# Differential attention in a trunk layer: components joined by the ratio of their sums, rotated and plain places scaled on different engines, another pair left unfilled

## The diff under test

In `merged`, the first component is no longer divided by its sum: the second is multiplied by lambda's factor times the ratio of the sums and added in one pass per query tile, and the norm's epsilon is multiplied by the first sum squared. `scaled` treats only places 16 to 63 of each 64; `turned` rotates raw values of places 0 to 15 and scales them by the factor, which it now also computes (`factor` is gone). `filler` leaves the third of every five pairs unfilled instead of the fifth.

```diff
@@ filler
-        if g == 3 or r % 5 == 4:
+        if g == 3 or r % 5 == 2:
             return None
-        n = r // 5 * 4 + r % 5
+        n = r // 5 * 4 + (0, 1, 0, 2, 3)[r % 5]
@@ copy_raw
             e.wait_ge(k.sem("d_qk"), G - 1)
+            e.wait_ge(k.sem("d_n"), G - 1)
@@ scaled
+        raw = self.RAW[G % 2].rearrange("p (g d) -> p g d", g=8)[:, :, 16:64]
+        out = self.QKb[G % 2].rearrange("p (g d) -> p g d", g=8)[:, :, 16:64]
+        tmp = raw[:, 4:8, :]
         e.wait_ge(k.sem("d_f"), G + 1)
         e.wait_ge(k.sem("d_c"), G + 1)
-        e.tensor_tensor(raw.rearrange("p (g d) -> p g d", g=8), raw.rearrange("p (g d) -> p g d", g=8),
-                        s.to_broadcast([128, 8, 64]), ALU.mult)
         if G >= 2:
             e.wait_ge(k.sem(f"d_t{G % 2}"), 16 * (G // 2))
-        gain = bass.AP(k.gdqk[:, 0:1].tensor, 0, [[128, 128], [64, 2], [0, 4], [1, 64]])
+        e.tensor_tensor(tmp, tmp, s[:, 4:8].to_broadcast([128, 4, 48]), ALU.mult)
+        e.tensor_tensor(out[:, 0:4, :], raw[:, 0:4, :], s[:, 0:4].to_broadcast([128, 4, 48]), ALU.mult)
         e.drain()
-        e.tensor_tensor(self.QKb[G % 2].rearrange("p (a b d) -> p a b d", a=2, b=4),
-                        raw.rearrange("p (a b d) -> p a b d", a=2, b=4), gain, ALU.mult).then_inc(k.sem("d_n"), 1)
+        e.tensor_tensor(out[:, 4:8, :], tmp, mid_bcast(k.gdqk[:, 80:128], 4), ALU.mult).then_inc(k.sem("d_n"), 1)
@@ merged
+        z = self.ACC[:, :, 128].rearrange("p (q r) -> p q r", r=2)
         e.drain()
-        e.reciprocal(self.rz, self.ACC[:, :, 128])
-        e.drain()
-        A2 = self.ACC.rearrange("p (q r) c -> p q r c", r=2)
-        rz2 = self.rz.rearrange("p (q r) -> p q r", r=2)
-        e.tensor_scalar(self.lr, rz2[:, :, 1], k.small[:, 0:1], None, ALU.mult)
+        e.reciprocal(self.rz, z[:, :, 1])
         if bl > 0:
             e.wait_ge(k.sem("x_o"), bl)
-        e.tensor_tensor(self.T0, A2[:, :, 0, 0:128], rz2[:, :, 0].to_broadcast([128, 4, 128]), ALU.mult)
+        e.scalar_tensor_tensor(self.ez, z[:, :, 0], 128.0 * EPS, z[:, :, 0], ALU.mult, ALU.mult)
         e.drain()
-        e.tensor_tensor(self.T1, A2[:, :, 1, 0:128], self.lr.to_broadcast([128, 4, 128]), ALU.mult)
+        e.scalar_tensor_tensor(self.lr, self.rz, k.small[:, 0:1], z[:, :, 0], ALU.mult, ALU.mult)
         e.drain()
-        e.tensor_tensor(self.T0, self.T0, self.T1, ALU.add).then_inc(k.sem("x_a"), 1)
+        for qt in range(4):
+            e.scalar_tensor_tensor(self.T0[:, qt, :], self.ACC[:, 2 * qt + 1, 0:128], self.lr[:, qt:qt + 1],
+                                   self.ACC[:, 2 * qt, 0:128], ALU.mult, ALU.add)
+        e.drain().then_inc(k.sem("x_a"), 1)
@@ turned
-        e.wait_ge(k.sem("d_n"), G + 1)
+        e.wait_ge(k.sem("d_c"), G + 1)
+        if G > 0:
+            e.wait_ge(k.sem("d_qk"), G)
...
+        e.wait_ge(k.sem("d_f0"), G + 1)
+        e.tensor_tensor(s, s, k.half[:, 0:8], ALU.pow).then_inc(k.sem("d_f"), 1)
         e.wait_ge(k.sem("d_rb"), G + 1)
-        e.tensor_tensor(self.QKb[G % 2].rearrange("p (g d) -> p g d", g=8)[:, :, 0:16], self.RA, self.RB, ALU.add
-                        ).then_inc(k.sem("d_qk"), 1)
+        e.tensor_tensor(self.RA, self.RA, self.RB, ALU.add).then_inc(k.sem("d_ra"), 1)
+        e.wait_ge(k.sem("d_ra"), G + 1)
+        e.wait_ge(k.sem("d_f"), G + 1)
+        if G >= 2:
+            e.wait_ge(k.sem(f"d_t{G % 2}"), 16 * (G // 2))
+        e.tensor_tensor(self.QKb[G % 2].rearrange("p (g d) -> p g d", g=8)[:, :, 0:16], self.RA,
+                        s.to_broadcast([128, 8, 16]), ALU.mult).then_inc(k.sem("d_qk"), 1)
@@ norm_block
-        e.tensor_scalar(self.sd, self.sd, 1.0 / 128.0, EPS, ALU.mult, ALU.add).then_inc(k.sem("x_f0"), 1)
+        e.tensor_tensor(self.sd, self.sd, self.ez, ALU.add).then_inc(k.sem("x_f0"), 1)
@@ pool (attention; the retention output stage likewise)
             if f and not f[2]:
-                self.factor(e, f[0], f[1])
-            elif f:
                 self.turned(e, f[0], f[1])
@@ turn
         e.wait_ge(k.sem("d_qk"), G + 1)
+        e.wait_ge(k.sem("d_n"), G + 1)
```

More of the change, by code:

```diff
@@ L1022, in pool @@
                 for n in range(4 * (d - 3), 4 * (d - 3) + 4):
-                    if 0 <= n - 2 < NT:
-                        diff.turned(e, 0, n - 2)
                     if 0 <= n - 1 < NT:
-                        diff.factor(e, 0, n - 1)
+                        diff.turned(e, 0, n - 1)
     def sp(self, e):
@@ L1070, in dve @@
         e.wait_ge(k.sem("dt_sub"), 16)
-        e.tensor_scalar(self.SUBG, self.SUBG, 0.8, None, ALU.mult)
+        e.tensor_scalar(self.SUBG, self.SUBG, 0.8 * math.sqrt(128.0), None, ALU.mult)
     def act(self, e):
@@ L1089, in dve_gains @@
         e.drain().then_inc(k.sem("dt_ab"), 1)
+        e.tensor_tensor(k.gdqk[:, 80:128], k.gdqk[:, 16:64], k.gdqk[:, 80:128], ALU.mult)
 class Diff:
@@ L1112, in __init__ @@
         self.ss8 = [k.small[:, 16 + 8 * i:24 + 8 * i] for i in range(2)]
-        self.rz, self.lr = k.small[:, 32:40], k.small[:, 40:44]
+        self.rz, self.ez, self.lr = k.small[:, 32:36], k.small[:, 36:40], k.small[:, 40:44]
         self.sd = k.small[:, 44:48]
@@ L1278, in scaled @@
         s = self.ss8[G % 2]
-        raw = self.RAW[G % 2]
+        raw = self.RAW[G % 2].rearrange("p (g d) -> p g d", g=8)[:, :, 16:64]
+        out = self.QKb[G % 2].rearrange("p (g d) -> p g d", g=8)[:, :, 16:64]
+        tmp = raw[:, 4:8, :]
         e.wait_ge(k.sem("d_f"), G + 1)
         e.wait_ge(k.sem("d_c"), G + 1)
-        e.tensor_tensor(raw.rearrange("p (g d) -> p g d", g=8), raw.rearrange("p (g d) -> p g d", g=8),
-                        s.to_broadcast([128, 8, 64]), ALU.mult)
         if G >= 2:
             e.wait_ge(k.sem(f"d_t{G % 2}"), 16 * (G // 2))
-        gain = bass.AP(k.gdqk[:, 0:1].tensor, 0, [[128, 128], [64, 2], [0, 4], [1, 64]])
+        e.tensor_tensor(tmp, tmp, s[:, 4:8].to_broadcast([128, 4, 48]), ALU.mult)
+        e.tensor_tensor(out[:, 0:4, :], raw[:, 0:4, :], s[:, 0:4].to_broadcast([128, 4, 48]), ALU.mult)
         e.drain()
-        e.tensor_tensor(self.QKb[G % 2].rearrange("p (a b d) -> p a b d", a=2, b=4),
-                        raw.rearrange("p (a b d) -> p a b d", a=2, b=4), gain, ALU.mult).then_inc(k.sem("d_n"), 1)
+        e.tensor_tensor(out[:, 4:8, :], tmp, mid_bcast(k.gdqk[:, 80:128], 4), ALU.mult).then_inc(k.sem("d_n"), 1)
     def keep_v(self, e, g, t):
@@ L1376, in dve, with turned @@
         self.outs(e, 31)
-    def factor(self, e, g, t):
+    def turned(self, e, g, t):
         k, G = self.k, g * 16 + t
         s = self.ss8[G % 2]
[L1381 to L1386, removed]
         raw = self.RAW[G % 2].rearrange("p (a b d) -> p a b d", a=2, b=4)
```

## What the kernel has to compute

```python
dq = _rope_partial(_rms(dq.reshape(B, S, 8, 2, 64), diff_q_norm), d_cos, d_sin)   # first 16 of 64 rotated
dk = _rope_partial(_rms(dk.reshape(B, S, 8, 2, 64), diff_k_norm), d_cos, d_sin)
# per block of queries, chunk-causal:
p = softmax(where(mask, q @ k.T / 8, -inf))          # per component r = 0, 1
a = p[:, :, 0] - lam * p[:, :, 1]
do = a @ v
do = _rms(do, diff_subln) * (1.0 - lam_init)         # rms over 128, eps 1e-6, lam_init 0.2
diff_out = do @ diff_w_o
```

## The kernel as it stood

| what | us |
|---|---|
| time, median of 3 runs (2535.16 to 2545.45) | 2538.35 |
| profiled execution, its own time | 2538.68 |
| its span in the trace (cores 2508.1 to 2536.6) | 2536.6 |
| TensorE busy | 2311.8 (91%) |
| VectorE busy | 1230.2 (48%) |
| ScalarE busy | 872.9 (34%) |
| GpSimd busy | 564.7 (22%) |
| attention stage, 1159 to 1661 us of the span | 502 |
| in it TensorE busy | 403.1 |
| in it VectorE, ScalarE, GpSimd busy | 316.5, 319.6, 240.1 |
| in it granted TensorE clock, four quarters | 0.93, 0.95, 0.97, 0.93 |

### One profiled run, no edit

The page is one execution under the profiler, slowest core; times in us unless marked ns, Lnnn a source line. Parts: engine busy times, 40 slices in busy tenths (PEclk is TensorE's granted clock), DMA queues, the critical chain, the costliest instruction groups (busy, mean ns, idle before and its releaser), DMA issues.

```text
span 2536.6 us, 38779 instructions; the slowest of 8 cores (2508.1 to 2536.6 us)
## 1 busy us (share of the span) xinstructions
PE 2311.8 (91%) x12848; PEld 1110.9 (44%) x12848; DVE 1230.2 (48%) x1974; ACT 872.9 (34%) x1524; POOL 564.7 (22%) x862
## 2 busy tenths in 40 slices
PE   1799999999999999997888887797999889999998
PEld 0344444444444444444444444544444334444443
DVE  2564333566566652434666666544121444334346
ACT  2111111245555552214666666755211221111113
POOL 2100000111111111433555555232344210000002
PEclk9999999999999999998999999998999989999999
DMA  9803330663352423223121112688112792321303
GB/s 214 139 8 50 50 51 3 133 141 57 56 76 38 71 51 58 43 42 61 25 48 26 26 26 64 89 115 142 26 26 34 141 158 34 50 35 16 50 1 133
DMA packets 281248, 165.35 MB, mean 65 GB/s; under 512 B 196448, under 2 KB 271584, under 8 KB 280928
## 3 DMA queue, kind: packets, MB, share of 16 engines
q0 software_dynamic: 76032, 76.55, 20.6%
q1 hardware_dynamic: 201424, 73.22, 14.7%
q10 hardware_dynamic: 3600, 13.11, 2.0%
HBM read 175.42 MB, written 16.78 MB: 76 GB/s over the span
## 4 chain that ended last, share of the span: by engine, by line
PE 73%; DMA 7%; DVE 6%; issue 3%; DVEq 3%; POOL 3%; ACT 3%; SPq 1%; ACTq 0%; POOLq 0%
PE pp L464 12%; PE pp L489 12%; PE pp L472 12%; PE pp L701 8%; DMA sb_HT<-sb_AR 4%; PE pp L1823 4%; PE pp L942 4%; PE pp L697 4%; PE pp L1167 4%; PE pp L1845 2%; PE pp L1843 2%; DMA sb_AR<-sb_AR 2%; PE pp L926 2%; PE pp L1218 2%; ACT sb_W L1253 1%
## 5 line engine op out<-in xcount | busy, mean ns | idle before, releaser
L464 PE MATMUL pp<-sb_HT,sb_W 128*128 128x512 bf16 x1408 | 337.6, 383 | 57.1 <-DMA sb_HT<-sb_AR 57.1
L515 ACT ACTIVATE sb_AR<-pp 128x512 f32<-128x512 f32 x176 | 105.1, 597 | 789.9 <-PE pp L464 789.9
L472 PE MATMUL pp<-sb_HT,sb_W 128*128 128x512 bf16 x1408 | 335.0, 381 | 2.8 <-DVE sb_X L1953 2.8
L489 PE MATMUL pp<-sb_W,sb_MT 128*128 128x512 bf16 x1408 | 317.0, 380 | 10.5 <-DVE sb_X L557 8.3
L551 DVE TENSOR_TENSOR sb_MT<-sb_AR,pp 128x512 bf16<-128x512 f32 x176 | 120.9, 687 | 408.3 <-PE pp L472 406.8
L557 DVE SCALAR_TENSOR_TENSOR sb_X<-pp,sb_X 128x512 f32<-128x512 f32 x384 | 259.5, 690 | 53.0 <-PE pp L489 52.9
L1253 ACT ACTIVATE sb_W<-pp 128x1024 bf16<-128x1024 f32 (+1 forms) x320 | 265.0, 908 | 36.2 <-PE pp L1196 21.4
L464 PEld LDWEIGHTS pp<-sb_HT,sb_W 128*128 128x128 bf16 x1408 | 138.6, 99 | 227.0 <-issue 64.4
L701 PE MATMUL pp<-sb_W,sb_HT 128*128 128x512 bf16 x1024 | 232.4, 381 | 0.0
L1167 PE MATMUL pp<-sb_W,sb_HT 128*128 128x512 bf16 (+1 forms) x1024 | 194.9, 337 | 30.8 <-DVE sb_X L1294 14.5
L489 PEld LDWEIGHTS pp<-sb_W,sb_MT 128*128 128x128 bf16 x1408 | 136.1, 98 | 183.5 <-issue 25.3
(11 more groups left out here) (167 smaller groups left out, 2945.0 us busy)
## 6 DMA issues: line engine op xcount, KB each, us to landing
sb_W<-out POOLq DMA_DIRECT2D x16, 768.0 KB, 7.2
sb_W<-ffn_g POOLq DMA_DIRECT2D x10, 1024.0 KB, 11.7
sb_W<-ffn_u POOLq DMA_DIRECT2D x10, 1024.0 KB, 14.0
sb_W<-ffn_d POOLq DMA_DIRECT2D x10, 1024.0 KB, 9.4
xs<-sb_X SPq DMA_DIRECT2D x16, 512.0 KB, 4.0
y<-sb_MT SPq DMA_DIRECT2D x16, 512.0 KB, 2.6
sb_AR<-xs ACTq DMA_DIRECT2D x13, 512.0 KB, 8.9
sb_X<-x ACTq DMA_DIRECT2D x12, 512.0 KB, 9.2
```

Source lines behind the costliest of these rows:

```text
L464: ins = e.matmul(ps[u % 2], wg[:, kk, c * 128:(c + 1) * 128], k.HT[:, kk, tb * 512:(tb + 1) * 512], start=kk == 0, stop=kk == 7)
L472: ins = e.matmul(ps[2 + u % 2], wu[:, kk, c * 128:(c + 1) * 128], k.HT[:, kk, tb * 512:(tb + 1) * 512], start=kk == 0, stop=kk == 7)
L489: ins = e.matmul(ps[4 + o % 4], self.AT[p % 2][:, c, j // 2 * 128:(j // 2 + 1) * 128], wd[:, c, j % 2 * 512:(j % 2 + 1) * 512], start=c == ...
L515: e.activation(self.SG[u % 3], k.ps[u % 2], AF.Silu).then_inc(k.sem("f_sg"), 1)
```

## Timing with the edit

Faster: a run takes 0.62% less time than it did.

The changed kernel took 2521.97 us (median of 24 runs), the kernel before 2540.34 us beside it. The ratio is 0.9938, 95% interval 0.9915 to 0.9962: faster by 0.6%, about 16 us.

What follows compares the result with a forecast made beforehand. Attention was taken as held by TensorE's short waits, the weight stages as bound by matmuls. Savings of 8 (accumulators), 6 (values) and 2 us (exponentials) gave 2538 - 16 = 2522 us; forecast 2523, between 2505 and 2540 us.

Steps and rivals of the forecast that it cites:

- the size of the join's saving: On VectorE in the differential attention: a join goes from near 2.5 to near 2.1 us, 10 us over 24 blocks.
- VectorE's summed work: Over the 24 blocks and 48 tiles that overlap with projections: 10 + 13 = 23 us less VectorE work.
- the 46 us of waits that end on it: TensorE's attention waits for VectorE's copies: 24.4 us for accumulators, 14.5 and 6.9 for values; a shorter VectorE queue reaches them directly.
- the scaling as the larger share: Tile scaling on VectorE: passes of 0.69 and 0.82 us become three taking 1.24 us, 13 us less over 48 tiles.
- The prediction's other side: Rotation products delay GpSimd's power; VectorE waits in all 48 tiles: 24 us added, 16 saved, near 2546 us; slower 0.07.
- the moved gap as a gain: Gap between half the value projections and next query-key projection; longest block's end gets a projection during accumulator copies; no separate size.
- ScalarE's order, which stays: TensorE's 38.7 us of waits for exponentials come from ScalarE's order of projection, copies and exponentials; only 2 us come off.

## Looking back

### Why the prediction's number was right and its reasons were not

**The time.** 2523 us was forecast and 2522 us measured. That close a hit was luck: the sum came out right because its terms missed in opposite directions. Forecast were 8 us off TensorE's waits for the accumulator copies, 6 us off those for the copies of the values and 2 us off those for the exponentials, 16 us in all. Between the two traces the first rose by 5.1 us and the others fell by 16.0 and 5.3 us, again 16 us in all.

**What made the kernel faster.** The main cause is the join. Changed alone it took 15.9 us off the attention stage (487.9 to 472.1 us; the whole change took 17.2) and gave a ratio to the kernel before of 0.9914 (0.9879 to 0.9949). It works as a shorter chain. From the start of the reciprocal to the start of GpSimd's square took 2.78 us before and 1.96 us with the new join alone. Behind the join come square, sum, power and output, each waiting for the one before on the other engine, and behind the output, in VectorE's queue, the copies that TensorE needs. Without projections a block of two pairs took 9.13 us before and 8.31 us with the new join: the 0.82 us of the join, one for one.

**Step that failed: the size of the join's saving.** The prediction shortened a join by 0.4 us, from 2.5 to 2.1 us. It was shortened by 0.82 us, twice that. The four new passes were counted one after the other at 0.36 us each, 1.44 us; they overlap, and took 1.14 us together.

**Step that failed: VectorE's summed work as the price of the 46 us of waits that end on it.** The prediction summed VectorE's work (23 us less) and held that a shorter queue reaches these waits directly. A sum of 0.69 us added to every block right behind the join's signal, 22 us of work in all, cost the stage 1.6 us; added just ahead of the signal it cost 19.3 us. Behind the signal it filled time in which VectorE waited for the square, and let the next scaling pass meet only the end of it, so that VectorE's busy time rose by 12 us only. What counts in this place is how early the chain to GpSimd and back starts, more than how much VectorE has to do. The join was forecast as the smaller of VectorE's two savings, 10 of 23 us; it was the one that paid.

**Step that failed: the scaling as the larger share.** It was credited with 13 of 23 us of work. In the changed kernel its passes took 66.8 us instead of 74.4, so 7.6 us were saved: the first of the three averaged 0.66 us and not 0.41, as it often ran beside GpSimd's square. Changed alone with the rotation it gave 2.8 us of the stage and a ratio of 0.9991 (0.9953 to 1.0030). The prediction's other side foresaw that VectorE's wait for a tile's power would rise by up to 24 us, with the rotation products ahead of the power. It did, from 25.6 to 49.3 us in the whole change and to 45.8 us with scaling and rotation alone. That side had these 24 us added to the time, and there it failed too: with scaling and rotation alone the stage was shorter, not longer.

**Step that failed: the moved gap as a gain.** The prediction held that moving the gap (the pair left unfilled) would ease the waits for the copies of the values and of the accumulators. The gap alone made the kernel slower, ratio 1.0070 (1.0042 to 1.0097), stage 18.2 us longer; with everything else changed it still costs 2.9 us (470.7 against 467.8 us with the old gap). It does not touch the waits for the values: on one core these were 23.4 us before, 22.8 us with the gap alone, 7.4 us with everything but the gap and 7.7 us in the whole change. Those for the accumulators it raises, from 22.0 to 41.0 us alone and from 20.9 to 30.1 us on top of the rest. What it does lower is the waits for the exponentials, by 5.1 us alone (38.2 to 33.1 us) and by 3.9 us on top of the rest; the prediction had these come from ScalarE's order, which stays, and left them nearly as they were.

The old unfilled pair was the last but one of each block of four pairs and the last of each block of eight, ahead of the accumulator copies that end the short blocks. In the interval from a block of two to a block of four it left a tile's sum inside the wait for the block's power; the new gap empties that wait and puts the wait for a tile's power ahead of the copy. The timelines show this order and the longer waits (0.65 to 1.68 us, 0.86 to 1.67 us in one block); no run moved one tile at a time, so the split between the two is open. The long blocks do gain from the new gap, as the prediction said of the longest: the intervals that end them are 13.0 us shorter in sum, those of the short blocks 15.3 us longer. Why the gap costs 18 us with the old join and scaling and only 3 us with the new ones was not tested; that the shorter chain and passes leave more room before each copy is an argument and not a measurement.

**Steps that held.** The gain lies in the attention stage; the rest of the span changed by 3 us (2038.6 to 2035.6 us). The sum of VectorE's savings was near, again by two misses: for the 24 blocks and 48 tiles with projections the join saved some 17 us where 10 were forecast (22.1 us of busy time in all 32 blocks, 80.2 to 58.1 us), the scaling 7.6 where 13 were. VectorE's busy time in the whole stage fell from 316.5 to 289.8 us.

**What the profile before had shown.** The chain of work that ended last runs through this loop in the attention stage: square, sum, power, output, accumulator copy, join. On core 5 (start, length, engine and line):

```profile
1359.11 1.05 POOL sb_AR L1429
...
1360.25 0.70 DVE sb_small L1343
...
1361.44 1.02 POOL sb_small L1407
...
1362.62 0.35 DVE sb_AR L1351
...
1364.00 0.12 DVE sb_X L1320
...
1366.98 0.69 DVE sb_AR L1336
```

From this join on the chain goes through the scaling pass and GpSimd's rotation to the next power. The prediction read only the table of waits, where an engine that waits and an engine that is full look the same to whoever waits for them.

### What to carry to other kernels

When a wait ends on an engine, ask whether that engine was working or itself waiting in its queue for a third one; if it waited, shorten the chain up to its signal. Work right behind the signal can be nearly free, as far as it fills the engine's next wait: here 22 us of it cost 1.6 us. An empty place in a software pipeline is best judged by what its absence or presence hides: here the filled place hid part of the wait for GpSimd's power, and a gap moved to ease one wait lengthened two others. When several edits are made together and the total comes out as forecast, time each alone: here the effect of each of the three was misjudged.

### What the runs showed of the hardware

A VectorE pass with two inputs in SBUF was held up by GpSimd's square of 128x512 beside it. In the changed kernel on core 6, the scaling pass of 128x192 took 1.10 us while the square ran, and 0.40 us where it did not (start, length):

```profile
1482.65 0.40 DVE L1287 TENSOR_TENSOR sb_AR<-sb_AR,sb_small 128x192 f32<-128x192 f32 x1 [1.33 <-POOL sb_small L1398]
...
1492.10 1.04 POOL L1435 TENSOR_TENSOR sb_AR<-sb_X 128x512 f32<-128x512 f32 x1 [0.84 <-DVEq L1340]
...
1492.25 1.10 DVE L1287 TENSOR_TENSOR sb_AR<-sb_AR,sb_small 128x192 f32<-128x192 f32 x1 [0.32 <-issue]
```

(The pass at 1482.65 us began while a GpSimd pass of 128x128 ran, for 0.18 us; that short one did not visibly delay it.) Over the stage this pass averaged 0.66 us where its two neighbours of the same size took 0.35 and 0.38. The square starts when the join is signalled and the pass is next in VectorE's queue, so the meeting repeats. With the join alone changed, the 12 scaling passes of 128x512 that met the square on core 5 took 1.50 us each and the other 36 took 0.69 us at most. With the sum (one input in SBUF) behind the join, the square and the sum ran side by side at their usual 1.04 and 0.69 us. The Trainium skill, page "SBUF — State Buffer", section "Who interferes with whom", says that a VectorE instruction with two SBUF inputs contends with a GpSimd instruction that reads SBUF, and one with a single such input, outside the performance modes that use two ports, does not; these times agree.

A power of four elements per partition took GpSimd 1.02 us and one of eight 1.65 us in the changed kernel, where its square of 128x512 took 1.04 us. On this chain, such a small operation weighs as much as a full pass.
